# Output projection ahead of the second MLP product: the order of TensorE's work in the token groups of a transformer block

**Trace summary.** How to read it: one execution, slowest core, us unless ns; L and a number is a source line. 1 busy time by engine, 2 the same in 40 slices (tenths; PEclk the granted TensorE clock), 3 DMA queues, 4 the chain that set the end, 5 groups by cost and what they waited for, 6 DMA issues and landing times.

```text
span 1986.3 us, 42628 instructions; the slowest of 8 cores (1967.7 to 1986.3 us)
## 1 busy us (share of the span) xinstructions
PE 1698.7 (86%) x15488; PEld 1030.5 (52%) x15488; DVE 924.9 (47%) x2445; ACT 876.0 (44%) x1047; POOL 451.6 (23%) x960
## 2 busy tenths in 40 slices
PE   3388864539999999999999999988869999899897
PEld 1255543215676667666676666655424444344343
DVE  2375322204546555564655556444342553464344
ACT  0021342611676767666676666667432131130220
POOL 3022221403334333343433333321000000000000
PEclk9789977769999999999999999999989999999998
DMA  9955444631534243143414202073234544553551
GB/s 169 185 155 145 127 124 116 96 74 25 55 50 76 31 76 59 33 76 59 78 31 76 39 10 39 18 115 84 88 106 152 170 160 169 142 202 132 157 180 64
DMA packets 161275, 195.74 MB, mean 99 GB/s; under 512 B 124080, under 2 KB 137904, under 8 KB 150192
## 3 DMA queue, kind: packets, MB, share of 16 engines
q1 hardware_dynamic: 137536, 130.39, 24.8%
q0 software_dynamic: 23536, 62.63, 17.0%
HBM read 189.54 MB, written 45.09 MB: 118 GB/s over the span
## 4 chain that ended last, share of the span: by engine, by line
PE 74%; DVE 8%; DMA 6%; issue 5%; ACT 3%; SPq 2%; POOL 1%; DVEq 0%; ACTq 0%; POOLq 0%
PE P L727 15%; PE P L770 12%; PE P L829 12%; PE P L855 10%; PE P L751 8%; PE P L731 6%; PE P L647 3%; PE P L695 2%; PE P L792 2%; PE P L664 2%; ACT cm L905 2%; PE P L844 1%; SPq L359 1%; DVE Wm L1064 1%; DMA xo_bf<-xoT 1%
## 5 line engine op out<-in xcount | busy, mean ns | idle before, releaser
L943 ACT ACTIVATE PT<-P,cst 128x1024 bf16<-128x1024 f32 (+1 forms) x576 | 599.0, 1066 | 150.5 <-PE P L751 145.4
L770 PE MATMUL P<-VX,PT 128*128 128x129 bf16 x4352 | 352.7, 222 | 26.1 <-DVE PT L1176 24.8
L770 PEld LDWEIGHTS P<-VX,PT 128*128 128x128 bf16 x4352 | 293.0, 99 | 92.4 <-issue 38.2
L751 PE MATMUL P<-KQ 64*128 64x128 bf16 x4352 | 229.0, 220 | 14.5 <-ACT PT L943 7.4
L1166 DVE CAST VX<-P 128x128 bf16<-128x128 f32 x256 | 74.6, 292 | 285.3 <-PE P L727 285.1
L727 PE MATMUL P<-wqkv,xo_bf 128*128 128x384 bf16 x1024 | 206.6, 329 | 0.0
L547 POOL TENSOR_TENSOR kq<-ra,rb 128x64 bf16<-128x64 f32 (+1 forms) x256 | 104.1, 407 | 427.1 <-DVE rb L1170 426.7
L751 PEld LDWEIGHTS P<-KQ 64*128 64x128 bf16 x4352 | 129.9, 94 | 80.3 <-issue 22.0
L829 PE MATMUL P<-h1T,W 128*128 128x512 bf16 x608 | 139.2, 392 | 30.7 <-DMA h1T<-h1b 30.7
L994 ACT ACTIVATE hr<-P,cst 128x512 f32<-128x512 f32 x128 | 86.4, 685 | 156.2 <-PE P L829 154.7
L727 PE MATMUL P<-wqkv,xn_bf 128*128 128x256 bf16 x1024 | 153.1, 277 | 0.0
(11 more groups left out here) (117 smaller groups left out, 2021.1 us busy)
## 6 DMA issues: line engine op xcount, KB each, us to landing
W<-wfb SPq DMA_DIRECT2D x39, 1024.0 KB, 4.8
Wb<-wfb SPq DMA_DIRECT2D x25, 1024.0 KB, 4.9
wfb<-w_ff POOLq DMA_DIRECT2D x16, 1024.0 KB, 8.8
wd<-Wm SPq DMA_DIRECT2D x8, 1280.0 KB, 5.2
Wm<-wd SPq DMA_DIRECT2D x8, 1280.0 KB, 7.0
xo<-xown POOLq DMA_DIRECT2D x16, 512.0 KB, 4.1
y<-h POOLq DMA_DIRECT2D x16, 512.0 KB, 2.9
wqkv<-w_qkv POOLq DMA_DIRECT2D x8, 768.0 KB, 8.2
```

The costliest lines, as they stand in the source:

```text
L751: mm = pe.matmul(P8[:, 2 * b.buf + c, i * 128:(i + 1) * 128], KQ[64 * c:64 * c + 64, key_block(sl), :], KQ[64 * c:64 * c + 64, 3 * b.j + 1 ...
L770: mm = pe.matmul(P8[:, 4 + b.jj % 2, c * 129:(c + 1) * 129], pt[:, c, i * 128:(i + 1) * 128], k.VX[b.h % 2][:, sl, 0:129], start=(b.first ...
L943: ac.activation(out=k.PT[b.n % 3][:, :, 0:n], in_=P8[:, 2 * b.buf:2 * b.buf + 2, 0:n], func=AF.Exp, bias=cst[:, 0:1], scale=0.125).then_in ...
```

**Starting point.**

| what | value |
|---|---|
| time before, median of 3 (lowest to highest) | 1981.22 us (1979.8 to 1985.01) |
| the profiled execution's own time | 1987.33 us |
| span of its slowest core, core 6 | 1986.3 us |
| spans of the 8 cores | 1967.7 to 1986.3 us |
| TensorE busy over the span | 86% |
| granted TensorE clock, 1516 to 1585 us (ff2, mix, ff2) | 1.00 |
| granted clock, 1585 to 1593 us | 0.83 |
| granted clock, 1593 to 1609 us | 0.87 |
| granted clock, 1609 to 1650 us | 1.00 |
| ReLU of one 128x512 tile on ScalarE, mean of one | 685 ns |

**Computes.**

```python
mixed = jnp.einsum('bsd,de->bse', g_att * att + g_conv * conv, w_out[l])   # D_MODEL = 1024
h = layer_norm(DEEPNORM_ALPHA * h + mixed, ln1_g[l], ln1_b[l])

ff = jnp.square(jax.nn.relu(jnp.einsum('bsd,df->bsf', h, w_ff1[l])))       # D_FF = 4096
ff = jnp.einsum('bsf,fd->bsd', ff, w_ff2[l])
h = layer_norm(DEEPNORM_ALPHA * h + ff, ln2_g[l], ln2_b[l])
```

**Change tried.** In each group but the last, mix(tg+1) comes ahead of both halves of ff2. To keep the PSUM banks apart, ff1 now writes banks 0 to 3 and the second half of ff2 banks 4 to 7; the waits follow the banks. The transpositions stand behind the weight loads of r = 8 to 11 in the queue instead of 12 to 15, and VectorE does ln1 of the next group ahead of the residual of ff2's first half.

```diff
 # program_sp
             if tg * 16 + r + NW < 64:
                 load_w(tg * 16 + r + NW)
-            if r >= 12 and tg < 3:
-                turn_h1(4 * (tg + 1) + r - 12)
+            if 8 <= r < 12 and tg < 3:
+                turn_h1(4 * (tg + 1) + r - 8)
 # program_pe, mix
-            pe.wait_ge(s["s_relu"], 32 * tg)
+            if tg >= 2:
+                pe.wait_ge(s["s_res2"], 8 * (tg - 1))
 # ff1
-            pe.wait_ge(s["s_res1"], 8)
+            pe.wait_ge(s["s_exp"], k.batches_to[H])
...
-            if n >= 4:
+            if f >= 4:
                 pe.wait_ge(s["s_relu"], n - 3)
+            elif f == 0 and tg:
+                pe.wait_ge(s["s_res2"], 8 * tg - 4)
             for c in range(KC):
-                mm = pe.matmul(P8[:, 4 + f % 4, :], ...
+                mm = pe.matmul(P8[:, f % 4, :], ...
 # ff2
-        if tg or hf:
-            pe.wait_ge(s["s_res2"], 8 * tg + 4 * hf)
+
+        if hf == 0:
+            pe.wait_ge(s["s_relu"], 32 * (tg + 1))
+        elif tg < 3:
+            pe.wait_ge(s["s_res1"], 8 * (tg + 2))
+        else:
+            pe.wait_ge(s["s_res2"], 8 * tg)
...
-                        mm = pe.matmul(P8[:, tbl, :], ...
+                        mm = pe.matmul(P8[:, 4 * hf + tbl, :], ...
     for tg in range(4):
         ff1(tg)
-        ff2(tg, 0)
         if tg < 3:
             mix(tg + 1)
+        ff2(tg, 0)
         ff2(tg, 1)
 # program_act, relu
-        ac.activation(out=k.hr[f % 4][:, :], in_=P8[:, 4 + f % 4, :], ...
+        ac.activation(out=k.hr[f % 4][:, :], in_=P8[:, f % 4, :], ...
 # program_dve, res2
-        ve.scalar_tensor_tensor(..., in1=P8[:, r, :],
+        ve.scalar_tensor_tensor(..., in1=P8[:, 4 * hf + r, :],
 # program_dve, order
+        if tg < 3:
+            ln1(tg + 1)
         for r in range(4):
             res2(tg, 0, r)
         if tg < 3:
-            ln1(tg + 1)
             for r in range(4):
                 res2(tg, 1, r)
```

More of the change, by code:

```diff
@@ L825, in ff1 @@
                 pe.wait_ge(s["d_w%d" % (q % NW)], 16 * (q // NW + 1))
-            if n >= 4:
+            if f >= 4:
                 pe.wait_ge(s["s_relu"], n - 3)
+            elif f == 0 and tg:
+                pe.wait_ge(s["s_res2"], 8 * tg - 4)
             for c in range(KC):
-                mm = pe.matmul(P8[:, 4 + f % 4, :], k.W[q % NW][:, c, (f % 4) * 128:(f % 4 + 1) * 128], k.h1T[:, c, :],
+                mm = pe.matmul(P8[:, f % 4, :], k.W[q % NW][:, c, (f % 4) * 128:(f % 4 + 1) * 128], k.h1T[:, c, :],
                                start=(c == 0), stop=(c == KC - 1))
@@ L843, in ff2 @@
                     for fl in range(8):
-                        mm = pe.matmul(P8[:, tbl, :], k.hidT[:, 8 * g8 + fl, tbl * 128:(tbl + 1) * 128],
+                        mm = pe.matmul(P8[:, 4 * hf + tbl, :], k.hidT[:, 8 * g8 + fl, tbl * 128:(tbl + 1) * 128],
                                        k.W[(16 * tg + 12 + g8) % NW][:, fl, :], start=(g8 == 0 and fl == 0),
@@ L854, in ff2 @@
                 for fl in range(8):
-                    mm = pe.matmul(P8[:, tbl, :], k.hidT[:, 8 * g8 + fl, tbl * 128:(tbl + 1) * 128], k.W[q % NW][:, fl, :],
+                    mm = pe.matmul(P8[:, 4 * hf + tbl, :], k.hidT[:, 8 * g8 + fl, tbl * 128:(tbl + 1) * 128], k.W[q % NW][:, fl, :],
                                    start=(g8 == 0 and fl == 0), stop=(g8 == 3 and fl == 7))
@@ L993, in relu @@
             ac.wait_ge(s["s_hid"], n - 3)
-        ac.activation(out=k.hr[f % 4][:, :], in_=P8[:, 4 + f % 4, :], func=AF.Relu, bias=cst[:, 0:1],
+        ac.activation(out=k.hr[f % 4][:, :], in_=P8[:, f % 4, :], func=AF.Relu, bias=cst[:, 0:1],
                       scale=1.0).then_inc(s["s_relu"], 1)
@@ L1282, in res2 @@
             ve.wait_ge(s["s_ff2"], 8 * tg + 4 * hf + 4)
-        ve.scalar_tensor_tensor(out=k.h1[tg % 2][:, r, hs], in0=k.h1[tg % 2][:, r, hs], scalar=ALPHA, in1=P8[:, r, :],
+        ve.scalar_tensor_tensor(out=k.h1[tg % 2][:, r, hs], in0=k.h1[tg % 2][:, r, hs], scalar=ALPHA, in1=P8[:, 4 * hf + r, :],
                                 op0=ALU.mult, op1=ALU.add).then_inc(s["s_res2"], 1)
```

**Outcome.** The kernel now needs 1.6% less time.

| | before | after |
|---|---|---|
| time, median of 4 | 1983.12 us (1979.8 to 1991.04) | 1951.97 us (1949.87 to 1953.76) |
| ratio, with its 95% interval | | 0.9837 (0.9805 to 0.9869) |
| profiled execution, slowest core | core 6, 1986.3 us | core 7, 1950.7 us |
| mean granted clock of the two dies | 0.942, 0.942 | 0.949, 0.950 |

The change makes the kernel 1.6% faster: 0.0163 of 1983 us is 32.3 us, with an interval of 26 to 39 us.

What follows compares the result with a forecast made beforehand. TensorE was taken to set the end in the four token groups, running without a break except at four places. 20.7 + 6.4 + 3.2 + 1.9 - 1.5, about 31 us, gave 1950.5 us, between 1945 and 1957 us.

Steps and rivals of the forecast that it cites:

- three breaks of 6.9 us ahead of the first MLP product: Three times ff1, the first MLP product, waits 6.9 us for transposed tokens; these waits, 20.7 us in all, should go.
- slow starts behind them: ff1 behind a break took 57.56, 57.36 and 57.27 us instead of 55.3; the 6.4 us too much should go.
- wait for VectorE ahead of the very last half: Before the last half of ff2, the second MLP product, TensorE waits 3.2 us for VectorE to empty banks; this should go.
- slow start behind it: The last half of ff2 took 29.49 us instead of 27.63; the 1.9 us too much should go.
- new wait for the last ReLU, with its slow start: In the last group, no mix stands between ff1 and ff2, so ff2 waits for the last ReLU: 1 to 2 us added.
- The transposition is late because of the queue, not because of its data.: ln1 finished 16 us before ff2 ended; the transposition stood in the queue behind a weight load waiting for that end.
- Mix, the output projection, comes 27.6 us earlier.: Named beside the transposition's new queue place, behind the load waiting for ff2's first half: mix comes 27.6 us earlier.
- The four transpositions, of about 6 us each, land some 20 us before they are needed.: They should land some 20 us before ff1 needs them, so three breaks and their slow starts go: 27 us.
- The banks.: The last half of ff2 gets banks that nobody is emptying: another 5 us gained.
- The other side, transpositions that hold the weights back,: Transpositions delay weight loads beyond five buffers, ff2 and ff1 wait: about 1990 us; chance of slower by over 0.3%: 0.02.

**Why the prediction was right.**

**The measured outcome and its main cause.** The kernel went from 1983.12 to 1951.97 us, a ratio of 0.9837 (0.9805 to 0.9869). The main cause is that the four DMA transpositions of the next group's tokens no longer stand in SyncE's queue behind weight loads that wait for the second half of the second MLP product, the last of them for its end. With the four transpositions alone moved ahead of those loads, and all else as before, the kernel took 1957.31 us, 27.0 us less than the kernel before; with the full change but the transpositions back at their old place it took 1983.63 us, a ratio of 0.9989 to the kernel before.

**The size.** 1950.5 us was forecast, in a range of 1945 to 1957 us, and 1951.97 us was measured. The sum held term by term. The stretch in its last line runs from the first matmul of the first MLP product to the last matmul, as a median over the cores.

| term | forecast | shown |
|---|---|---|
| three breaks of 6.9 us ahead of the first MLP product | -20.7 us | no such wait left |
| slow starts behind them | -6.4 us | three products of 55.25 us instead of 57.56, 57.36 and 57.27 |
| wait for VectorE ahead of the very last half | -3.2 us | gone |
| slow start behind it | -1.9 us | 27.64 instead of 29.49 us |
| new wait for the last ReLU, with its slow start | +1.5 us | 1.18 us, and 27.79 instead of 27.63 us behind it: +1.3 us |
| sum | about -31 us | -30.0 us over the stretch of the token groups, -32.3 us (-26 to -39) over the kernel |

**The transposition is late because of the queue, not because of its data.** The queue is the cause, as said, but the reason given, tokens normalized 16 us before the second product ended, leaves out a link. The transposition reads a bf16 copy of the tokens, and there are two buffers for four copies. Before, the fourth copy was ready only at 1580.1 us, 6.2 us before its transposition left at 1586.34 us, since it had to wait until the second transposition had landed. That wait comes from the queue as well, and moving all four transpositions ahead removes both. When the projection was done early but the transpositions were left late, the first block's copy was ready 35.7 us before its transposition left, the fourth block was normalized 43.8 us before, and TensorE still stood for 6.9 us three times.

**Mix, the output projection, comes 27.6 us earlier.** It did, but it was named beside the queue as if both gave the transpositions their time, and this half of the reason adds nothing that the runs can see. In the old order, with the projection between the halves, the transpositions moved and the last half in other banks, the kernel took 1952.59 us, a ratio of 0.9842, level with the full change at 0.9837. The prediction could have suspected it from its own rows: tokens that are normalized 16 us early don't have to be earlier.

**The four transpositions, of about 6 us each, land some 20 us before they are needed.** Right. The last one left at 1553.82 us, transpositions took 6.8 to 7.9 us to land on that core, and the product began at 1580.95 us: 19 to 20 us.

**The banks.** The forecast gave 5 us to the last half of the second product writing PSUM banks of its own. With that edit alone the kernel took 1982.15 us, 2.8 us less (0.6 to 4.8), and the stretch of the token groups fell by 4.2 us. Within it, the time from the start of the second product in the last group to the last matmul fell from 60.4 or 60.5 to 55.4 us on each of the 8 cores. So the term is right, at 5.0 us; the smaller figures carry the scatter of the rest of the kernel.

**The other side, transpositions that hold the weights back,** did not come. With the five buffers TensorE waited for no weights, not even when the four transpositions held the queue for 28 us in one piece. Whether the transpositions slow the loads at all is open: from issue to landing a load took 4.8 to 5.9 us before and 5.1 to 6.5 us after (medians of the 8 cores), and 4.8 to 6.1 us with only the banks changed and the transpositions at their old place.

**What to carry to other kernels.**

A queue that issues in order passes the wait of one DMA on to all behind it. When an engine waits for a DMA, compare the time at which its data was ready with the time at which it was issued, and look at which instruction stood ahead of it. Take the data that the DMA really reads, and ask what that data had waited for: here the tokens were normalized 16 us before the issue, but the copy of them 6.2 us before, held up by an earlier DMA of the same queue. Moving the issue of the transpositions brought 26 of the 30 us that the token groups gained from a rearrangement of matmuls, banks and waits. And count a break of several us on TensorE as longer than it shows: behind 6.9 us of idle time came about 2 us lost to slow matmuls, behind 1.2 us only 0.2 us.

**What the runs showed of the hardware.**

What the granted clock did at three breaks of different length. Windows of TensorE in the kernel before: the 6.85 us break and the 6 us behind it, then the 3.15 us break and the 6 us behind it (window, its us, PE busy, granted clock, DMA share, GB/s).

```profile
1585.90:1592.75 6.85, 0.00 (x1) 0.82 0.71 191
1592.75:1594.75 2.00, 2.00 (x5) 0.50 0.00 0
1594.75:1596.75 2.00, 2.00 (x6) 0.50 0.00 0
1596.75:1598.75 2.00, 2.00 (x9) 0.91 0.00 0
1944.49:1947.64 3.15, 0.00 (x0) 1.00 0.00 0
1947.64:1949.64 2.00, 2.00 (x8) 0.77 0.00 0
1949.64:1951.64 2.00, 2.00 (x6) 0.50 0.00 0
1951.64:1953.64 2.00, 2.00 (x9) 0.88 0.00 0
```

Behind the longer break the matmuls began at 0.50, which is 1.2 GHz, and ran there for about 4 us. Through the shorter break the grant stayed at 1.00, which is 2.4 GHz, and fell to 0.50 only when matmuls were running again. The two cost nearly the same, 2.3 us (57.56 less 55.25) and 1.85 us, for breaks of 6.9 and 3.2 us. In the kernel after, the 1.18 us break cost next to nothing, 0.16 us (27.79 less 27.63): the same view, but with the columns of all engines behind PE's (PEld, DVE, ACT, POOL), has

```profile
1884.86:1886.04 1.18, 0.00 (x0) 0.03 (x1) 0.25 (x1) 0.69 (x1) 0.00 (x0) 1.00 0.00 0
1886.04:1888.04 2.00, 2.00 (x10) 0.94 (x11) 0.44 (x1) 0.00 (x0) 0.00 (x0) 1.00 0.89 250
```

The Trainium skill (page "TensorE: Matmul & The Clock Gate", section "What's actually happening") says that the gate passes either half or all of the pulses and nothing between; the stretches that show 0.77 to 0.91 here lie at a change from one level to the other, which fits. The same page's section "Wait — 56ns, not 53.3ns?" has matmuls of 512 columns at the full clock starting 215.7 ns apart, and 55.25 us for 256 of them, 215.8 ns each, agrees.

A transposition of one block landed sooner where no weight load was issued between the transpositions. From 1500 to 1900 us, one took 6.0 to 7.2 us from issue to landing in the kernel before (medians of the 8 cores), where each goes out 0.4 to 0.5 us behind a load of 1 MB, and 3.1 to 3.6 us in the kernel with only the transpositions moved, where the four go out one behind the other. That the load ahead makes the difference is not shown apart from the rest of that edit. The last landing of 6.1 us stood on the path ahead of the first MLP product in the kernel before; what a shorter landing alone would have gained there was not measured.
